# A hybrid decoder layer on one core: skip factors as one row, step weights in four loads, one table set for Exp and Ln, Silu of z later

## The edit

The skip factors of the 64 heads (`ssd_d`) are loaded as one row, broadcast to 128 partitions, and VectorE copies them into `d_col` by two small copies; before, two loads brought them in transposed. The row and the two other vectors are issued behind the load of unit 4, and the step weights in four parts behind units 6, 9, 12 and 15. ScalarE is told to load a table set that holds Exp and Ln before stage B, before stage C and in the step projection. In stage C, z leaves its banks by Copy, its Silu is done at unit 7 right after the Silu of x, and the set of Exp and Ln is loaded behind it; VectorE's gate waits for it.

```diff
--- before.py
+++ after.py
@@ -42,6 +42,7 @@
 V_SSDN = 320
 V_QUERY = 352
 NEG = -30000.0
+EXP_LN = "natural_log_exp_and_others"
 PH, PK, PN = 8, 16, 128
 QUAD = 4
 GA_PAIRS = ((3, 4), (5, 6), (3, 4), (5, 6), (0, 1), (3, 4), (5, 6), (7, 3))
@@ -228,6 +229,7 @@
         u_pos = place("dt_u_pos", [P, T], at_s + 1024)
         dtT = place("dt_dtT", [P, T], at_s + 2048)
         daT = place("dt_daT", [P, T], at_s + 3072)
+        d_row = place("dt_d_row", [P, H], at_sig)
         d_w = sem("d_w")
         d_vec = sem("d_vec")
         d_const = sem("d_const")
@@ -257,7 +259,7 @@
         dag = place("c_dag", [P, TB, HPG], at_s + 43648)
         ssd = {n: sem("c_" + n) for n in (
             "pad", "evac", "conv", "xc", "tr", "btok", "cbm", "xdt", "dag", "diff", "sub", "min", "exp", "wts",
-            "cs", "ecs", "prev", "ce", "y", "skip", "yz", "sq", "fold", "sum", "rs", "yn", "yhi", "ylo")}
+            "zs", "cs", "ecs", "prev", "ce", "y", "skip", "yz", "sq", "fold", "sum", "rs", "yn", "yhi", "ylo")}
         first_p = lambda p: isinstance(p, int) and p == 0
 
         o_tr = sem("o_tr")
@@ -476,16 +478,17 @@
 
                 for u in range(U_AB):
                     ab_load(u, COL_A, 0, u)
-                sp.dma_start(w_raw[:, :].rearrange("p (k n) -> p k n", k=KD),
-                             w_in[0, :, COL_DT:COL_DT + P].rearrange("(k p) n -> p k n", p=P)).then_inc(d_w, 16)
-                sp.dma_start(bias[0:H, :], ssd_dt_bias.rearrange("o h -> h o"),
-                             allow_slow_non_contiguous=True).then_inc(d_vec, 16)
-                sp.dma_start(a_log[0:H, :], ssd_a_log.rearrange("o h -> h o"),
-                             allow_slow_non_contiguous=True).then_inc(d_vec, 16)
-                heads = ssd_d.rearrange("o (c h) -> h (o c)", h=2)
-                for h in range(2):
-                    sp.dma_start(d_col[64 * h:64 * h + 64, :], heads[h:h + 1, :].to_broadcast([64, KC]),
-                                 allow_slow_non_contiguous=True).then_inc(d_vec, 16)
+                    if u in (6, 9, 12, 15):
+                        k = 4 * ((u - 6) // 3)
+                        sp.dma_start(w_raw[:, :].rearrange("p (k n) -> p k n", k=KD)[:, k:k + 4, :],
+                                     w_in[0, :, COL_DT:COL_DT + P].rearrange("(k p) n -> p k n", p=P)[:, k:k + 4, :]
+                                     ).then_inc(d_w, 16)
+                    if u == 4:
+                        sp.dma_start(d_row[:, :], ssd_d[0:1, :].to_broadcast([P, H])).then_inc(d_vec, 16)
+                        sp.dma_start(bias[0:H, :], ssd_dt_bias.rearrange("o h -> h o"),
+                                     allow_slow_non_contiguous=True).then_inc(d_vec, 16)
+                        sp.dma_start(a_log[0:H, :], ssd_a_log.rearrange("o h -> h o"),
+                                     allow_slow_non_contiguous=True).then_inc(d_vec, 16)
                 with sp.Fori(1, N_AB) as it:
                     for u in range(U_AB):
                         ab_load(U_AB * it + u, COL_A, it, u)
@@ -657,10 +660,11 @@
 
                 def dt_step(m):
                     if m == 8:
-                        act.wait_ge(d_w, 16)
+                        act.wait_ge(d_w, 64)
                         nc.scalar.activation(w_hi[:, :], w_raw[:, :], ACT.Copy).then_inc(d_hi, 1)
                     if m == 13:
-                        act.wait_ge(d_vec, 64)
+                        nc.scalar.preload_act_table_set(EXP_LN)
+                        act.wait_ge(d_vec, 48)
                         nc.scalar.activation(a_exp[0:H, :], a_log[0:H, :], ACT.Exp).then_inc(d_act, 1)
                         act.wait_ge(d_proj, 1)
                         nc.scalar.activation(u_ln[0:H, :], bank[2][0:H, 0:T], ACT.Abs, bias=bias[0:H, :]).then_inc(d_act, 1)
@@ -683,11 +687,16 @@
                     for i in range(2):
                         nc.scalar.activation(zs[:, 2 * i:2 * i + 2, :],
                                              bank[i][:, :].rearrange("p (j t) -> p j t", j=2),
-                                             ACT.Silu).then_inc(ssd["evac"], 1)
+                                             ACT.Copy).then_inc(ssd["evac"], 1)
 
                 def silu_x(p):
                     act.wait_ge(ssd["conv"], 24 * p + 24)
                     nc.scalar.activation(xc[:, :, :], xc[:, :, :], ACT.Silu).then_inc(ssd["xc"], 1)
+
+                def silu_z(p):
+                    act.wait_ge(ssd["evac"], 5 * p + 5)
+                    nc.scalar.activation(zs[:, :, :], zs[:, :, :], ACT.Silu).then_inc(ssd["zs"], 1)
+                    nc.scalar.preload_act_table_set(EXP_LN)
 
                 def b_tokens(p):
                     act.wait_ge(ssd["tr"], 3 * p + 3)
@@ -729,6 +738,8 @@
                             evacuate(p)
                         if u == 6:
                             silu_x(p)
+                        if u == 7:
+                            silu_z(p)
                         if u == 8:
                             b_tokens(p)
                         if u == 10:
@@ -1106,6 +1119,12 @@
                                             yT_hi[:, here, :].bitcast(F32), ALU.subtract).then_inc(b_olo, 1)
 
                 def dt_step(m):
+                    if m == 6:
+                        dve.wait_ge(d_vec, 48)
+                        both = d_row[:, :].rearrange("p (c h) -> p h c", h=2)
+                        for h in range(2):
+                            half = slice(64 * h, 64 * h + 64)
+                            nc.vector.tensor_copy(d_col[half, :], both[half, h, :])
                     if m == 9:
                         dve.wait_ge(d_hi, 1)
                         nc.vector.tensor_tensor(w_lo[:, :], w_raw[:, :], w_hi[:, :].bitcast(F32),
@@ -1191,6 +1210,7 @@
                             in1=bank[5 + j // 2][:, (j % 2) * T:(j % 2 + 1) * T],
                             op0=ALU.mult, op1=ALU.add).then_inc(ssd["skip"], 1)
                     dve.wait_ge(ssd["skip"], 4 * p + 4)
+                    dve.wait_ge(ssd["zs"], p + 1)
                     nc.vector.tensor_tensor(yz[:, :, :], yz[:, :, :], zs[:, :, :], ALU.mult).then_inc(ssd["yz"], 1)
 
                 def fold(r):
```

## The program it belongs to

```python
def hybrid_mixer(n, w_in, ...):
    u = n @ w_in
    u_a, u_b, u_c, u_g = jnp.split(u, [A_IN, A_IN + B_IN, A_IN + B_IN + SSD_IN], axis=-1)
    y_a = short_conv_mixer(u_a, conv_a_w) @ w_branch_a
    y_b = stick_breaking_attention(u_b) @ w_branch_b      # log_sigmoid, exp
    y_c = mamba2_ssd(u_c, ...) @ w_branch_c
    g_a, g_b, g_c = jnp.split(jax.nn.sigmoid(u_g), 3, axis=-1)
    return (g_a * y_a + g_b * y_b + g_c * y_c) @ w_out

def mamba2_ssd(u, conv_w, conv_b, dt_bias, a_log, d_skip, norm_w):
    z, xbc, dt = jnp.split(u, [SSD_WIDTH, SSD_WIDTH + SSD_XBC], axis=-1)
    xbc = jax.nn.silu(causal_depthwise_conv(xbc, conv_w, conv_b))
    dt = jax.nn.softplus(dt + dt_bias)
    a = -jnp.exp(a_log)
    ...
    y = y_diag + y_off + xs * d_skip.reshape(SSD_GROUPS, SSD_HPG)[:, :, None]
    yg = (y * jax.nn.silu(z)).reshape(bsz, seq, SSD_GROUPS, -1)
    yg = yg * lax.rsqrt(jnp.mean(yg * yg, axis=-1, keepdims=True) + EPS)
    return yg.reshape(bsz, seq, SSD_WIDTH) * norm_w

h = h + hybrid_mixer(rmsnorm(h, norm_mix_w), ...)
h = h + peer_ffn(rmsnorm(h, norm_ffn_w), ...)    # product-key retrieval of experts
out = rmsnorm(h, final_norm_w)
```

## Where the time went without the edit

| what | value |
|---|---|
| time, median of 3 runs | 3657.72 us (3655.78 to 3658.47) |
| the profiled execution's span | 3653.4 us |
| PE busy | 3493.2 us (96%) |
| DVE busy | 2281.0 us (62%) |
| ACT busy | 1774.5 us (49%) |
| PE waiting for `f_lo` at L78, whole span | 91.1 us in 49 waits, longest 39.7 us |
| the same from 560 to 885 us (stage B) | 25.1 us in 22 waits |
| the same from 1060 to 1700 us (stage C) | 16.0 us in 12 waits |
| granted PE clock from 30 to 100 us, from 100 to 400 us | 0.72, 1.00 |
| `d_col<-in_ssd_d`, 2 loads of 8 KB, from issue to landing | 31.6 us (median) |
| `dt_w_raw<-in_w_in`, 1 load of 1024 KB | 7.3 us |

### One profiled run, no edit

One profiled execution on the slowest core, in us unless ns is written; L12 is line 12 of the kernel. 1 busy time (PEld: TensorE's weight loads), 2 busy tenths in 40 slices (PEclk: granted clock), 3 DMA queues, 4 the chain that ended last, 5 costly groups with the idle time before them and its releaser, 6 DMA issues.

```text
span 3653.4 us, 70562 instructions
## 1 busy us (share of the span) xinstructions
PE 3493.2 (96%) x23289; PEld 3188.1 (87%) x23289; DVE 2281.0 (62%) x2906; ACT 1774.5 (49%) x2537; POOL 27.5 (1%) x32
## 2 busy tenths in 40 slices
PE   4999999999999999999999989999999999999998
PEld 4999788888789999987778989999999988888887
DVE  2555444444446777776455699988889955554555
ACT  3444434444434554555444533446777744444444
POOL 0000000000000000000000000000000000000000
PEclk8999999999999999999999999999999999999999
DMA  4666665555665455445667667676666677667765
GB/s 108 175 176 182 171 182 155 142 144 152 183 192 165 145 154 150 146 135 164 186 190 208 182 151 165 165 175 166 161 159 159 158 192 193 194 192 214 201 193 167
DMA packets 486714, 620.19 MB, mean 170 GB/s; under 512 B 80576, under 2 KB 345120, under 8 KB 485408
## 3 DMA queue, kind: packets, MB, share of 16 engines
q1 hardware_dynamic: 486560, 618.12, 62.9%
HBM read 613.62 MB, written 4.19 MB: 169 GB/s over the span
## 4 chain that ended last, share of the span: by engine, by line
PE 82%; DVE 7%; ACT 4%; issue 2%; DMA 2%; SPq 1%; DVEq 0%; ACTq 0%
PE bank L78 26%; PE bank L80 25%; PE bank L79 25%; PE bank L1673 3%; ACT f_hi L122 2%; DVE w_lo L1519 2%; DVE f_lo L127 2%; PE bank L2094 2%; DMA w_raw<-in_peer_down 1%; DVE w_raw L1512 1%; SPq L449 1%; DMA f_raw<-in_w_in 0%; SPq L524 0%; ACT L684 0%; DMA w_raw<-in_peer_up 0%
## 5 line engine op out<-in xcount | busy, mean ns | idle before, releaser
L127 DVE TENSOR_TENSOR f_lo<-f_raw,f_hi 128x768 fp32r<-128x768 f32 (+2 forms) x640 | 748.8, 1171 | 865.7 <-ACT f_hi L122 865.1
L122 ACT ACTIVATE f_hi<-f_raw 128x768 fp32r<-128x768 f32 (+2 forms) x640 | 648.4, 1015 | 934.8 <-PE bank L80 889.0
L78 PE MATMUL bank<-xT_hi,f_hi 128*128 128x256 f32 x2560 | 745.9, 291 | 92.3 <-DVE f_lo L127 75.2
L79 PE MATMUL bank<-xT_lo,f_hi 128*128 128x256 f32 x2560 | 724.9, 283 | 0.0
L80 PE MATMUL bank<-xT_hi,f_lo 128*128 128x256 f32 x2560 | 724.7, 283 | 0.0
L78 PE MATMUL bank<-xT_hi,w_hi 128*128 128x256 f32 x2048 | 591.2, 289 | 21.3 <-DVE w_lo L1519 21.3
L78 PEld LDWEIGHTS bank<-xT_hi,f_hi 128*128 128x128 f32 x2560 | 490.4, 192 | 110.0 <-DVE f_lo L127 44.3
L79 PE MATMUL bank<-xT_lo,w_hi 128*128 128x256 f32 x2048 | 578.9, 283 | 0.0
L80 PE MATMUL bank<-xT_hi,w_lo 128*128 128x256 f32 x2048 | 578.8, 283 | 0.0
L1611 DVE TENSOR_TENSOR w_lo<-w_raw,w_hi 128x1024 fp32r<-128x1024 f32 x256 | 313.6, 1225 | 340.5 <-PE bank L80 333.3
L79 PEld LDWEIGHTS bank<-xT_lo,f_hi 128*128 128x128 f32 x2560 | 491.3, 192 | 1.9 <-issue 1.7
(11 more groups left out here) (268 smaller groups left out, 4970.6 us busy)
## 6 DMA issues: line engine op xcount, KB each, us to landing
w_raw<-in_peer_down SPq DMA_DIRECT2D x1024, 128.0 KB, 3.6
w_raw<-in_peer_up SPq DMA_DIRECT2D x1024, 128.0 KB, 2.7
f_raw<-in_w_in SPq DMA_DIRECT2D x1024, 96.0 KB, 2.3
f_raw<-in_w_in SPq DMA_DIRECT2D x256, 256.0 KB, 2.9
f_raw<-in_w_in SPq DMA_DIRECT2D x384, 128.0 KB, 2.8
f_raw<-in_w_branch_c SPq DMA_DIRECT2D x256, 128.0 KB, 2.7
f_raw<-in_w_branch_a SPq DMA_DIRECT2D x128, 128.0 KB, 2.7
f_raw<-in_w_branch_b SPq DMA_DIRECT2D x128, 128.0 KB, 2.7
```

The costliest lines, as they stand in the source:

```text
L78: nc.tensor.matmul(out, lhs[0], rhs[0], start=start, stop=False, skip_group_check=True)
L79: nc.tensor.matmul(out, lhs[0], rhs[1], start=False, stop=False, skip_group_check=True)
L122: nc.scalar.activation(self.hi[u % 2][:, 0:cols], self.raw[u % 4][:, 0:cols], ACT.Copy).then_inc(self.hi_done, 1)
L127: nc.vector.tensor_tensor(self.lo[u % 2][:, 0:cols], self.raw[u % 4][:, 0:cols], self.hi[u % 2][:, 0:cols].bitcast(F32), ALU.subtract).the ...
```

## Timing with the edit

The kernel now needs 1.8% less time.

The changed kernel takes 3590.52 us (median of 4 runs, 3588.44 to 3597.12) against 3657.34 us before (median of 4 runs): 66.8 us less, a ratio of 0.9822 (95% interval 0.981 to 0.9834). The forecast was 3602 us, 56 us less. The direction holds, and the gain is 10.8 us larger than the forecast's sum.

The account below looks back on a forecast made before the run. TensorE was taken as busy for 96% of the span, so only its standstills could be won: 41 + 10 + 5 = 56 us, giving 3602 us. The range held some 15 us of remaining stall above and better loops below.

Parts of the forecast that it names:

- The early wait: Early weight tiles: replacing the two skip-factor loads by one row removes TensorE's 39.71 us wait; 41 us net.
- The restart: Behind the early TensorE wait: granted clock averages 0.72 from 30 to 100 us; wait and restart together cost about 43 us.
- The 2 us: Early weight tiles: allowance against the gain, because small loads now stand ahead of them.
- The attention loop: Table load for Ln ahead of a split TensorE waits for goes; eight steps of 1.28 us give 10 us.
- The second load in each step: Attention: table load before the attention weights is hidden behind a wait for VectorE and gives nothing.
- The state-space loop: Silu table load ahead of each step's split goes: eight times 1.28 us, 10 us, less 5 us given back.
- The 5 us: State-space loop: given back for later Silu (1.08 us) and preload (1.28 us) ahead of a split with 1.7 us in hand.
- The strongest way to the other side: Step weights' pieces restore the stall; later Silu and preload delay TensorE 2.4 us in eight steps: about 3661 us; slower 0.02.

## Looking back

### Why the forecast of 56 us met 66.8 us

The main cause of the result is the two loads of skip factors: 4,096 values of 4 bytes, each moved by itself, stood in the DMA queue ahead of weight tiles, and TensorE waited 39.71 us for the tiles behind them. With only these loads replaced by one row, the kernel took 3614.82 us against 3652.99 us of the kernel before on the same chip, and the wait fell to 2.26 us. The second cause is one table load of 1.28 us on ScalarE ahead of a split, in each of eight steps of attention and of eight of the state-space stage; with only the ScalarE part (the table sets named, and the Silu of z later) the kernel took 3623.24 us against 3652.99 us. Four loads of the step weights for one, by themselves, gave nothing clear of noise (3650.66 us, ratio 0.9994 with an interval from 0.9985 to 1.0004). One by one the three parts save 1.06%, 0.06% and 0.86%, together 1.98%, and the whole change saved 1.78% (1.66 to 1.90): they add up, about within their errors. By stretches of the trace, the gain is 42.4 us to the end of the short convolution where 41 us were forecast, 10.9 us for attention where 10 us were, and 14.4 us for the state-space stage where 5 us were; the state-space stage is where most of the 10.8 us beyond the forecast came from. Two stretches that the forecast left out, the gates of A (1.3 us less) and the code behind the branch output of C (2.4 us more; it is unchanged, and single traces differ by more than that there), make up the rest.

**The early wait: right.** 41 us were forecast, from 39.71 us of wait and some 3 us of restart at a lower clock, less 2 us for the small loads. The trace shows 42.4 us: the first load of A's gates is issued at 298.3 us where it was 340.7 us. The restart was sized rightly: behind the wait the granted clock was 0.50 (the 1.2 GHz level) from 96.4 to 102.0 us and 1.00 from 104 to 106 us, which costs an estimated 3 us. The 2 us were not given back: the row, the two vectors and the parts of the step weights take SyncE 0.4 to 0.6 us each to issue, and between 28 and 100 us the trace lists no wait of TensorE for a weight tile. It went the other way: with the row alone this mark came 39.3 us earlier and a wait of 2.26 us was left, so some 3 us of the 42.4 us come with the step weights in parts and the earlier place of the small loads, taken together. With the parts alone, where the long wait remained, the mark came 2.5 us earlier (338.2 us), and the time of 3650.66 us is not clear of noise. The cause was a guess between the 1 MB of step weights and the 16 KB of skip factors, and bytes alone would have named the wrong one. Two things in the trace of before pointed at the small load: its two halves landed 22.2 and 41.1 us after their issue while the 1 MB took 7.3 us, and SyncE was held for 18.91 us at the next issue of a weight tile. This is that issue in the timeline of the kernel before:

```profile
55.89 18.91 SPq L449 DMA_DIRECT2D f_raw<-in_w_in  x1
```

With one of the two old loads left, 2,048 single values, TensorE's wait was 21.35 us, about half; the two other transposed loads, vectors of 64 values that landed after 5.5 and 5.1 us, show that it is not a fixed price of such a load. The Trainium skill has the rule for this ("DMA: Bandwidth & Descriptors", section "Rules for kernel authors"): a strided last dimension "Lowers to one descriptor per element". The packet counts agree, 1,920 fewer when 2,048 values gave way to 128 rows. The number of pieces is not all of it: the step weights are 2,048 pieces too, of 512 bytes, and landed after 7.3 us where 2,048 single values took 22.2 us. Why a single value costs more than a longer piece is not shown.

**The attention loop: right.** 10 us were forecast for eight steps of 1.28 us. The trace shows 9.0 us over the seven steps in the loop, 1.29 us each, and 1.9 us in the stage behind, where the eighth step's work lies. TensorE's wait behind the Ln fell from 2.11 to 0.83 us, by the very length of the load. The second load in each step, ahead of the attention weights, was forecast to be worth nothing, since ScalarE waited for VectorE behind it; TensorE's wait there is 1.12 us in both traces.

**The state-space loop: the step that failed.** The forecast was 10 us from the load at the step's start, less 5 us because the Silu of z and the preload behind it (1.08 and 1.28 us) would delay the split of unit 8. The trace shows 11.2 us in stage C and 3.2 us in the stage behind, where its eighth step's work lies. The mechanism was right, and two sizes were off.

The 5 us were not given back. The prediction put the time in hand ahead of that split at 1.7 us; it is 3.3 us, more than the 2.36 us that were added. Before, ScalarE idled 1.07 us ahead of this split, and its lower part was ready at 1229.42 us (1227.93 and 1.49), while the next release by TensorE came only at 1231.65 us, 2.23 us later. Lines of the timeline of the kernel before, ScalarE and VectorE:

```profile
1226.63 1.27 ACT L122 ACTIVATE f_hi<-f_raw 128x1280 fp32r<-128x1280 f32 x1 [1.07 <-PE bank L80]
...
1227.93 1.49 DVE L127 TENSOR_TENSOR f_lo<-f_raw,f_hi 128x1280 fp32r<-128x1280 f32 x1 [0.66 <-ACT f_hi L122]
...
1231.65 1.27 ACT L122 ACTIVATE f_hi<-f_raw 128x1280 fp32r<-128x1280 f32 x1 [3.32 <-PE bank L80]
```

After, the split has no idle time ahead of it, and its lower part is ready at 1173.23 us, still 0.9 us before that release. Lines of the timeline of the kernel after:

```profile
1167.03 1.04 ACT L698 ACTIVATE c_zs<-c_zs 128x1024 f32<-128x1024 f32 x1
1168.09 1.28 ACT L699 ACT_TABLE_LOAD   x1
1169.39 1.06 ACT L733 ACTIVATE yT_hi<-c_yz 128x1024 f32 x1
1170.35 1.26 ACT L123 ACTIVATE f_hi<-f_raw 128x1280 fp32r<-128x1280 f32 x1
...
1171.75 1.48 DVE L128 TENSOR_TENSOR f_lo<-f_raw,f_hi 128x1280 fp32r<-128x1280 f32 x1
...
1174.12 1.27 ACT L123 ACTIVATE f_hi<-f_raw 128x1280 fp32r<-128x1280 f32 x1 [2.35 <-PE bank L81]
```

And a load on the path cost more than its 1.28 us. From the first copy of the banks to TensorE's start behind its wait for the split it is 6.72 us before (1197.34 to 1204.06) and 5.28 us after (1141.49 to 1146.77): 1.44 us. Lines of the timeline of the kernel before, ScalarE and TensorE:

```profile
1197.34 1.58 ACT L680 ACTIVATE c_xpad<-bank 128x512 f32<-128x512 f32 x3 [2.32 <-PE bank L80]
...
1200.88 0.39 PE L78 MATMUL bank<-xT_hi,f_hi 128*128 128x256 f32 x1 [0.47 <-ACT c_zs L684]
```

TensorE's wait for the split fell by only 0.70 us (1.48 to 0.78), and a wait of 0.47 us for the copy of z, which the prediction did not name, went whole; the remaining 0.27 us stand in no listed wait. Neighbouring ScalarE instructions overlap by 0.1 us or more (the copy of z starts at 1142.94 us, before the three copies ahead of it end at 1143.07 us), and a load between them takes that away. With only the Silu moved and no set named, a step fell by 1.43 us, from 70.76 to 69.33 us. So the table load at the step's start is the cause in this stage, and the common set, which takes away the loads for Ln and Exp at unit 3, is worth 0.2 us a step here. Eight steps at 1.43 us and seven at 0.2 us make 12.9 us; the other 1.5 us of the 14.4 us lie in the stage behind the loop, and their cause stays open.

The Trainium skill ("ScalarE: Activation LUTs", section "What ACT_TABLE_LOAD costs") gives a load 1283 ns, as this trace does, and 1380 ns of drain besides, about 2.66 us for a switch. This case shows 1.44 us. By the page's price eight steps of stage C would have given an estimated 21 us where 14.4 us were measured.

**What the forecast left out.** In the two kernels that name the table set in the step projection (the whole change, and the ScalarE part alone), the gates and branch output of A took 182.2 and 182.3 us; in the five others of this document they took 183.6 to 185.2 us. The forecast had no term for this.

**The strongest way to the other side** was that the 2,048 pieces of the step weights caused the early wait and would bring it back in four parts, and that the later Silu and its table load would delay TensorE by 2.4 us in each of eight steps: 3661 us. (The terms that the prediction names come to about 3657 us: 3657.7 us, less 20 us for the table loads, plus eight times 2.4 us.) The run with only the row rules the step weights out, since they stayed one load there and the wait still fell to 2.26 us. The run with the four parts alone rules them out from the other end as well: they neither took the wait away (38.26 us) nor added to it. The delay did not come either, as the lines above show.

### What to carry to other kernels

A load of single values can hold its queue far longer than its bytes suggest: look for small loads whose time to landing is far over that of large ones, and for a jump in the duration of the issue behind them. Bring such data in as rows and spread it with an engine. A table load is worth its length, plus the lost overlap, only where an engine waits behind it, so price each by the wait that ends last. Before charging for work that is moved ahead of a split, work out the time in hand there: the idle time ahead of the split, plus the time by which its result was early.

### What the runs showed of the hardware

- A single value of 4 bytes, in loads of 2,048 of them, added about 9 ns to TensorE's wait (39.71 us with two loads, 21.35 us with one). One such load, 8 KB in all, landed 22.2 us after its issue, while 1 MB in 2,048 pieces of 512 bytes landed after 7.3 us.
- Behind 4,096 such values SyncE was held for 18.91 us at the issue of one weight tile, where the same line's median is 0.32 us; behind 2,048 of them the longest issue of that line was 4.07 us, and with none, the row in their place, 1.77 us. Such loads can hold the issuing engine too, and the hold grew faster than their number.
- TensorE, busy and at a granted clock of 1.00 until the wait of 39.71 us, ran at 0.50 (1.2 GHz) behind it, from 96.4 to 102.0 us, and at 1.00 (2.4 GHz) from 104 to 106 us. Without the wait, the clock from 30 to 100 us is 1.00 throughout.
- A switch of the activation table between two short instructions cost 1.44 us, 1.28 us of it the load, where the instructions around it overlap without it. Between Exp and the Ln that reads its result, which do not overlap (the Exp ends at 587.20 us, the Ln starts at 587.23 us), it cost 1.28 us.
